# Start of an encoder kernel on eight cores: the first sums move from GpSimd to VectorE, and the first products and transposes take other turns

### What is the reference?

```python
def rms_norm(x, g):
    y = x * lax.rsqrt(jnp.mean(x * x, axis=-1, keepdims=True) + RMS_EPS)
    return y * g

def swiglu(x, w1, w2):
    z = x @ w1                       # w1: 1024 x 5632
    return (jax.nn.silu(z[..., :FFN_HIDDEN]) * z[..., FFN_HIDDEN:]) @ w2

h = h + MACARON * rms_norm(swiglu(rms_norm(h, ffn1_norm_pre), ffn1_w1, ffn1_w2), ffn1_norm_post)
```

### What does the change do?

The four sums of S1 move from GpSimd to VectorE, each behind a norm. The norms 6 and 7 move ahead of the splits of turns 10 and later. GpSimd keeps S3, does the last right sum (T4) after all of S3, and waits in S3 for the turn of the A11 block that it reads. The turns go by blocks of A22 and S1, then all of S3, S2 and S4. P7 moves from behind turn 23 to behind turn 20, P6 from behind turn 27 to behind turn 24, and P4 and P3 stay behind turn 27. The lists of VectorE and ScalarE follow.

```diff
--- before.py
+++ after.py
@@ -126,9 +126,8 @@
 SLOTS = 7
 QUARTERS = ("B11", "B22", "B12", "B21")
 SUMS = ("T1", "T3", "T2", "T4")
-TURNS = [(x, b) for b in range(4) for x in ("A11", "A12")] + \
-    [("A22", 0), ("S1", 0), ("A22", 1), ("S1", 1), ("S3", 0), ("A22", 2), ("S1", 2), ("S3", 1), ("A22", 3), ("S1", 3),
-     ("S3", 2), ("S3", 3)] + [(x, b) for x in ("S2", "S4") for b in range(4)]
+TURNS = [(x, b) for b in range(4) for x in ("A11", "A12")] + [(x, b) for b in range(4) for x in ("A22", "S1")] + \
+    [(x, b) for x in ("S3", "S2", "S4") for b in range(4)]
 
 
 def product_order(u):
@@ -475,8 +474,8 @@
             "sq0_done root0_done inv0_done u0_made turned0 uhi0 ulo0")
         silu_done, prod_done, hid_stored, sums_made, sums_stored, y_added = sems(
             "silu_done prod_done hid_stored sums_made sums_stored y_added")
-        f1_done, f1_sum, f1_hi, f1_lo, f1_kept, f1_out, s13_made, s24_made = sems(
-            "f1_done f1_sum f1_hi f1_lo f1_kept f1_out s13_made s24_made")
+        f1_done, f1_sum, f1_hi, f1_lo, f1_kept, f1_out, s1_made, s3_made, s24_made = sems(
+            "f1_done f1_sum f1_hi f1_lo f1_kept f1_out s1_made s3_made s24_made")
         quarter_in = [sem(f"quarter_in{n}") for n in range(4)]
 
         x_again = quarter_in + [sem("x_again4")]
@@ -629,21 +628,23 @@
             norm(4)
             item_hi_act(act, 1)
             norm(5)
-            keep(8, 9)
+            norm(6)
+            keep(8, 10)
+            norm(7)
             p1_keep(act, 0)
-            keep(9, 10)
-            norm(6)
-            keep(10, 13)
-            norm(7)
+            keep(10, 14)
             item_hi_act(act, 2)
-            keep(13, 20)
-            item_hi_act(act, 3)
+            keep(14, 16)
+            keep(16, 18)
             act.wait_ge(ident_ready, 1)
             nc.scalar.activation(ident_r[:, :], ident[:, :], ACT.Copy).then_inc(identr_ready, 1)
+            item_hi_act(act, 3)
             p5_keep(act, 0)
+            keep(18, 20)
             item_hi_act(act, 4)
-            keep(20, 24)
+            keep(20, 22)
             p7_keep(act, 0)
+            keep(22, 24)
             item_hi_act(act, 5)
             keep(24, 28)
             item_hi_act(act, 6)
@@ -664,8 +665,14 @@
                     nc.vector.tensor_tensor(left_lo[x][:, :, cols], turn_place(i).rearrange("p (k n) -> p k n", n=P),
                                             left_hi[x][:, :, cols].bitcast(F32), ALU.subtract).then_inc(ulo0, 1)
 
+            def s1(b):
+                dve.wait_ge(u0_made, 4 + b + 1)
+                nc.vector.tensor_tensor(s1_f[:, b, :], x_in[:, 4 + b, 0:HALF], x_in[:, 4 + b, HALF:D], ALU.add
+                                        ).then_inc(s1_made, 1)
+
             def s2(b):
-                dve.wait_ge(s13_made, 2 * b + 2)
+                dve.wait_ge(s1_made, b + 1)
+                dve.wait_ge(s3_made, b + 1)
                 dve.wait_ge(turned0, turned_before("A11", b))
                 lower = x_in[:, b, 0:HALF]
                 nc.vector.tensor_tensor(lower, s1_f[:, b, :], lower, ALU.subtract).then_inc(s24_made, 1)
@@ -687,50 +694,51 @@
             item_lo_dve(dve, 0)
             rest(6, 8)
             norm(4)
+            s1(0)
             item_lo_dve(dve, 1)
             norm(5)
+            s1(1)
+            norm(6)
+            s1(2)
             rest(8, 10)
-            norm(6)
-            rest(10, 13)
             norm(7)
+            s1(3)
+            rest(10, 14)
             item_lo_dve(dve, 2)
-            rest(13, 15)
+            rest(14, 16)
             s2(0)
-            rest(15, 17)
             s2(1)
-            rest(17, 20)
+            rest(16, 18)
             item_lo_dve(dve, 3)
             s2(2)
+            rest(18, 19)
             s2(3)
-            rest(20, 24)
+            rest(19, 20)
+            s4(0)
+            s4(1)
             item_lo_dve(dve, 4)
-            for b in range(4):
-                s4(b)
-            rest(24, 28)
+            rest(20, 22)
+            s4(2)
+            s4(3)
+            rest(22, 28)
 
         def start_pool(pool):
-            def s1(b):
-                pool.wait_ge(u0_made, 4 + b + 1)
-                nc.gpsimd.tensor_tensor(s1_f[:, b, :], x_in[:, 4 + b, 0:HALF], x_in[:, 4 + b, HALF:D], ALU.add
-                                        ).then_inc(s13_made, 1)
-
             def s3(b):
-                pool.wait_ge(s13_made, 2 * b + 1)
+                pool.wait_ge(s1_made, b + 1)
+                pool.wait_ge(turned0, turned_before("A11", b))
                 lower = x_in[:, 4 + b, 0:HALF]
-                nc.gpsimd.tensor_tensor(lower, x_in[:, b, 0:HALF], lower, ALU.subtract).then_inc(s13_made, 1)
+                nc.gpsimd.tensor_tensor(lower, x_in[:, b, 0:HALF], lower, ALU.subtract).then_inc(s3_made, 1)
 
             unit_sums(pool, nc.gpsimd, 0, SUMS[:3])
             for b in range(4):
-                s1(b)
                 s3(b)
-                if b == 1:
-                    unit_sums(pool, nc.gpsimd, 0, SUMS[3:])
+            unit_sums(pool, nc.gpsimd, 0, SUMS[3:])
 
         def start_turns(pe, first, last):
             for i in range(first, last):
                 x, b = TURNS[i]
                 made, count = {"A11": (u0_made, b + 1), "A12": (u0_made, b + 1), "A22": (u0_made, 4 + b + 1),
-                               "S1": (s13_made, 2 * b + 1), "S3": (s13_made, 2 * b + 2), "S2": (s24_made, b + 1),
+                               "S1": (s1_made, b + 1), "S3": (s3_made, b + 1), "S2": (s24_made, b + 1),
                                "S4": (s24_made, b + 5)}[x]
                 pe.wait_ge(made, count)
                 if i >= 4:
@@ -771,13 +779,15 @@
             product_pe(pe, 0, "P1")
             start_turns(pe, 8, 10)
             product_pe(pe, 0, "P2")
-            start_turns(pe, 10, 20)
+            start_turns(pe, 10, 18)
             product_pe(pe, 0, "P5")
-            start_turns(pe, 20, 24)
+            start_turns(pe, 18, 21)
             product_pe(pe, 0, "P7")
-            start_turns(pe, 24, 28)
-            for product in FIRST_ORDER[4:]:
-                product_pe(pe, 0, product)
+            start_turns(pe, 21, 25)
+            product_pe(pe, 0, "P6")
+            start_turns(pe, 25, 28)
+            product_pe(pe, 0, "P4")
+            product_pe(pe, 0, "P3")
 
             def down_step(step):
                 n, k = divmod(step, GROUPS)
```

### Where does the old version spend its time?

How to read it: one execution, slowest core, us unless ns; L and a number is a source line. 1 busy time by engine, 2 the same in 40 slices (tenths; PEclk the granted TensorE clock), 3 DMA queues, 4 the chain that set the end, 5 groups by cost and what they waited for, 6 DMA issues and landing times.

```text
span 1136.8 us, 13550 instructions; the slowest of 8 cores (1108.4 to 1136.8 us)
## 1 busy us (share of the span) xinstructions
PE 1050.7 (92%) x4781; PEld 868.3 (76%) x4781; DVE 807.1 (71%) x1048; ACT 550.1 (48%) x851; POOL 259.7 (23%) x188
## 2 busy tenths in 40 slices
PE   4799999999999999989999989299899999688996
PEld 3678888888888888868878878298677888576885
DVE  5876766676676666647668595735976936779987
ACT  6543333333333333433334554634284746566886
POOL 2502221221122112200000020535244410824000
PEclk9999999999999999988888889689899999899998
DMA  7033423332333232897687554556144487988993
GB/s 221 4 93 111 120 75 112 112 112 84 111 111 108 88 108 98 228 247 244 182 275 218 164 162 165 152 136 225 56 118 136 161 252 224 335 263 256 324 317 125
DMA packets 129764, 188.52 MB, mean 166 GB/s; under 512 B 9018, under 2 KB 65392, under 8 KB 129696
## 3 DMA queue, kind: packets, MB, share of 16 engines
q1 hardware_dynamic: 121248, 157.38, 45.6%
q0 software_dynamic: 8448, 30.27, 8.3%
HBM read 162.72 MB, written 24.90 MB: 165 GB/s over the span
## 4 chain that ended last, share of the span: by engine, by line
PE 73%; DVE 13%; DMA 5%; ACT 3%; issue 3%; POOL 2%; SPq 0%; DVEq 0%; ACTq 0%; POOLq 0%
PE acc L446 23%; PE acc L448 23%; PE acc L447 23%; DMA down_raw<-ffn_w 3%; DVE w_lo L432 2%; DVE keys L1531 2%; DVE item_lo L841 2%; DMA x_in<-x 1%; ACT w_hi L428 1%; PE acc L1688 1%; PE acc L1682 1%; PE acc L2207 1%; PE acc L1283 1%; DVE S_lo L664 0%; PE acc L1786 0%
## 5 line engine op out<-in xcount | busy, mean ns | idle before, releaser
L432 DVE TENSOR_TENSOR w_lo<-w_raw,w_hi 128x1024 fp32r<-128x1024 f32 x121 | 168.3, 1410 | 55.5 <-ACT w_hi L428 52.9
L428 ACT ACTIVATE w_hi<-w_raw 128x1024 fp32r<-128x1024 f32 x150 | 156.8, 1059 | 72.9 <-PE acc L448 60.7
L446 PE MATMUL acc<-item_hi 128*128 128x512 f32 x308 | 131.8, 428 | 8.0 <-DVE item_lo L841 7.9
L446 PE MATMUL acc<-S_hi,item_hi 128*128 128x512 f32 x352 | 137.3, 390 | 1.6 <-ACT p_c L972 0.9
L448 PE MATMUL acc<-S_hi,item_lo 128*128 128x512 f32 x352 | 137.0, 389 | 0.0
L447 PE MATMUL acc<-S_lo,item_hi 128*128 128x512 f32 x352 | 136.9, 389 | 0.0
L447 PE MATMUL acc<-item_lo,item_hi 128*128 128x512 f32 x308 | 130.4, 423 | 0.0
L448 PE MATMUL acc<-item_hi,item_lo 128*128 128x512 f32 x308 | 130.1, 423 | 0.0
L841 DVE TENSOR_TENSOR item_lo<-item_f,item_hi 128x512 fp32r<-128x512 f32 x88 | 76.9, 874 | 59.3 <-ACT item_hi L826 59.3
L841 DVE TENSOR_TENSOR item_lo<-down_raw,item_hi 128x512 fp32r<-128x512 f32 x110 | 84.2, 783 | 46.0 <-ACT item_hi L826 45.9
L826 ACT ACTIVATE item_hi<-down_raw 128x512 fp32r<-128x512 f32 x110 | 67.0, 625 | 88.5 <-PE acc L448 72.8
(11 more groups left out here) (363 smaller groups left out, 2146.7 us busy)
## 6 DMA issues: line engine op xcount, KB each, us to landing
w_raw<-ffn_w SPq DMA_DIRECT2D x66, 512.0 KB, 7.6
down_raw<-ffn_w SPq DMA_DIRECT2D x99, 256.0 KB, 4.5
w_raw<-w_in SPq DMA_DIRECT2D x46, 512.0 KB, 5.0
quarter<-ffn_w SPq DMA_DIRECT2D x88, 256.0 KB, 4.1
down_raw<-hid_dram SPq DMA_DIRECT2D x77, 256.0 KB, 4.2
hid_dram<-hid_sum POOLq DMA_DIRECT2D x11, 1024.0 KB, 6.1
hid_dram<-hid_f POOLq DMA_DIRECT2D x11, 512.0 KB, 3.2
x_in<-x SPq DMA_DIRECT2D x8, 512.0 KB, 11.7
```

Of the source, the lines that this page charges most:

```text
L428: nc.scalar.activation(w_hi[:, b % SPLIT, :], w_raw[raw_slot(b)][:, :], ACT.Copy).then_inc(whi_ready, 1)
L432: nc.vector.tensor_tensor(w_lo[:, b % SPLIT, :], w_raw[raw_slot(b)][:, :], w_hi[:, b % SPLIT, :].bitcast(F32), ALU.subtract).then_inc(wlo_ ...
L446: nc.tensor.matmul(acc, a_hi, b_hi, start=first, stop=False, skip_group_check=more)
```

### How long did it take before?

| what | before |
|---|---|
| median of 3 runs | 1134.39 us (1128.18 to 1213.97) |
| the profiled execution's own time | 1138.6 us |
| span of its slowest core (of 1108.4 to 1136.8) | 1136.8 us |
| TensorE busy over the span | 1050.7 us (92%) |
| VectorE, ScalarE, GpSimd busy over the span | 807.1, 550.1, 259.7 us |
| TensorE busy in 18 to 30 us, 30 to 45 us, 45 to 60 us | 9.70, 10.12, 14.07 us |
| VectorE busy in the same stretches | 10.44, 13.69, 10.98 us |
| ScalarE busy in the same stretches | 7.95, 8.13, 8.21 us |
| GpSimd busy in the same stretches | 7.50, 14.38, 0.00 us |

### Did it help?

New time over old: 1.0062, so slower.

In twenty runs each on the same chip the changed kernel took 1138.17 us (median) and the kernel before 1131.82 us. The ratio is 1.0062, with a 95% interval of 1.0043 to 1.0080: slower by about 7 us, a small loss and clear of the noise.

What follows compares the result with a forecast made beforehand. The first 60 us were taken as bound by a relay of GpSimd, turn, ScalarE, VectorE and product. P5 at 40.5 us, three products and three waits put item_lo 5 at 60.7, not 55.0; 4 us counted gave 1138 us (1128 to 1145).

Steps and rivals of the forecast that it cites:

- P5 earlier by 1.4 us: Before P5: of TensorE's 3.7 us wait for GpSimd's S1 sums, about 1.4 us arrives; P5 starts near 40.5 us.
- From P5's end to P7: P7 stands behind p5_keep, a keep, and a rest, S2 and a rest on VectorE: 3.2 us.
- From P7's end to P6: P6 stands behind a turn (0.4 us estimated), a keep and five VectorE operations after P7: about 4.4 us.
- From P6's end to the split item_lo 5: After P6 the last three turns, their keeps and rests, and only then item_lo 5: about 3.6 us.
- The load of B22 behind the two next splits: Way to unit 1: two next splits free B22's buffer, its 4.02 us load follows, and unit 1 waits for it.
- the discount: At item_lo 5's later end: some steps overlap, so only 4 us of the 5.7 us count.
- The three steps behind P5: Waits from P5's end to P7, P7 to P6, and P6 to item_lo 5: 3.2, 4.4 and 3.6 us.
- The undiscounted sum: 40.5 + 3 x 3.0 + 3.2 + 4.4 + 3.6 = 60.7 us for item_lo 5, before 55.0: 5.7 us.
- The strongest way to the other side: The 3.7 us return whole, splits run during products, P6 starts some 3 us earlier than before: 1131 us; no separate chance given.

### Why was the prediction right?

The main cause: TensorE does its list in order, and the change put two products, P7 and P6, ahead of turns (transposes) that ScalarE and VectorE were waiting for. From the start of P5 to the next unit the kernel lost 8.6 us by it, lost clock included, and the next unit came 6.3 us later. With P7 and P6 alone put back behind their old turns the changed kernel took 0.9974 of the time before (0.9912 to 1.0035); with those two products moved in the kernel before, and the splits around them in step, it took 1.0080 (1.0012 to 1.0149). The additions on VectorE are not the cause: with them back on GpSimd the time stayed at 1.0086 (1.0023 to 1.0149).

The forecast was a small loss, 1138 us, within 1128 to 1145; measured were 1138.17 us. The mechanism was right. The agreement to a fraction of a microsecond is luck: the forecast started from 1134.39 us and added 4, while the kernel before took 1131.82 us in the later runs and the loss was 6.4 us between the medians and 7 by the ratio. The steps:

- P5 earlier by 1.4 us, of the 3.7 that TensorE had waited for GpSimd's sums. Measured against each core's first product: 2.3 us in the changed kernel, 1.1 and 1.4 us in two kernels that do the same up to P5. The size was right, but nothing derives it: the 3.7 us less the 2.7 us of new work on VectorE would be 1.0. TensorE still waits 1.2 us there for low parts from VectorE.
- From P5's end to P7, 3.2 us of keeps, rests (the two halves of a split) and an S2 sum. Measured: 6.2 us from start to start, of which the product takes 3.0, so 3.2.
- From P7's end to P6, 4.4 us. In the four cores where P7 ran at full clock: 7.3 us from start to start, so 4.3.
- From P6's end to the split item_lo 5 and with it P4, 3.6 us. P4 starts 6.6 us after P6 in the six cores that ran P6 at full clock, so 3.6.
- TensorE's clock was in no term. In five of the eight cores it fell within P7, P6 or P4: in four P7 took 4.6 us and not 3.0, in two P6 took 4.2 and 4.4, in one of these P4 took 4.6. Over P5 to P4 this adds 1.4 to 3.2 us.
- The load of B22 behind the two next splits as the way to unit 1: right. With these two splits put ahead of the last rests, unit 1 came 3.1 us earlier.
- The step that was mis-sized is the discount, "Some of these steps overlap, so I count 4 us of the 5.7". The three steps behind P5 came to 11.1 us of the forecast 11.2 where the clock stayed up, so nothing of them overlapped: each stands between the end of one product and the start of the next. The undiscounted sum, 5.7 us, meets the 5.6 us by which P4 came later in the median core (6.3 at unit 1), but partly by two errors that offset each other: P5 came 0.9 us earlier than forecast, and the lost clock added about 1.5. In the three cores without lost clock P4 came some 4 us later.
- The strongest way to the other side was 1131 us, with the splits running during the products and P6 some 3 us earlier than before. With the two products back behind their turns the turns, keeps and rests of S2 and S4 do run beside P7 and P6, but P6 starts only 0.2 us earlier than before, and the ratio of 0.9974 cannot be told from 1. So that gain is not shown either way round; the loss alone is.

### What carries over to other kernels?

When a product moves ahead in an engine's list, ask what stood there before: here a turn of 0.45 us that two other engines waited for was worth more than the product of 3 us that overtook it. Issue the feeding steps first and let the long product run while they are split; a relay that began when a product ended was added to the time in full (3.2, 4.3 and 3.6 us). And when a list ends with steps that wait for such a relay, put everything that is ready, above all what frees a buffer for a load, ahead of them: two splits moved ahead brought the next unit 3.1 us earlier.

### What did the runs show of the hardware?

A wait of 1.9 us was followed by a lower clock in half of the cores. In the changed kernel TensorE waited 1.88 us ahead of P7 in all eight cores, after three turns (12 transposes). In four of them the granted clock fell within the first microsecond of P7, and P7 took 4.6 us and not 3.0; in the other four it did not fall there, and which cores are hit was not explained. After the wait of 2.6 us ahead of P6 it fell in two cores. With P7 and P6 behind their old turns, where these waits were under 0.6 us, it fell in neither product in any core. Stretches of P5, P7 and P6 in the changed kernel's slowest core (busy us of each engine, then granted clock, DMA share, GB/s):

```profile
39.90:42.80 2.90, 2.90 (x13) 2.36 (x14) 2.90 (x6) 0.19 (x1) 0.30 (x1) 1.00 0.14 20
47.20:50.20 3.00, 3.00 (x9) 2.31 (x8) 1.14 (x2) 0.00 (x0) 0.00 (x0) 0.50 0.00 0
55.00:57.80 2.80, 2.80 (x12) 2.29 (x13) 0.46 (x1) 0.00 (x0) 0.00 (x0) 1.00 0.00 0
```

The clock was 0.50, that is 1.2 GHz, in the middle stretch, and 1.00, 2.4 GHz, in the others; matmuls followed each other every 0.43 us instead of 0.23. (The Trainium skill, TensorE: Matmul & The Clock Gate, part 1, names these two levels; this stretch agrees, 0.50 and 1.00.) In the kernel with the early splits P7 is hit in five cores.

The norm of a block on VectorE takes 1.28 us alone, and 2.11 and 2.32 us in the changed kernel where one of GpSimd's S3 sums had started before it and ran beside it. In one core of the kernel before the norm started first, twice: it kept 1.28 and 1.30 us, and the S3 sum beside it took 2.23 and 2.13 (1.28 alone). So the two delay each other. It was seen in the traces and not tested by itself.
